# One buffer for h instead of two, and an eleventh row in the ring of gathered expert rows

## The diff under test

The ring of gathered rows has eleven places instead of ten, so a gather is issued once the row eleven places back has been used. The two buffers of h become one, and the first step that writes it waits until every earlier block's h has been copied into the accumulator. The SBUF taken is the same.

```diff
-RING = 10
+RING = 11
...
-        h2 = sb("h2", [P, 2, D])
+        h2 = sb("h2", [P, D])
...
-                        src = h2[:, part(l, b), :]
+                        src = h2[:]
...
-                        act.activation(acc[:, cs], h2[:, part(l, b), cs], ACT.Copy).then_inc(h_placed, 1)
+                        act.activation(acc[:, cs], h2[:, cs], ACT.Copy).then_inc(h_placed, 1)
...
                 if kind == "ln_h":
-                    h = h2[:, part(l, b), :]
+                    h = h2[:]
                     if e == 0:
+                        if 3 * l + b > 0:
+                            v.wait_ge(h_placed, 2 * (3 * l + b))
                         normed(h, x[:, b, :])
```

## The computation

```python
def peer_ffn(h, wq, keys, u_tab, v_tab):
    ...
    experts = e1 * PEER_N_KEYS + e2
    gates = jax.nn.softmax(best_s, axis=-1).astype(h.dtype)
    ...
    def block(args):
        xb, eb, gb = args
        u = jnp.take(u_tab, eb, axis=0)
        act = jax.nn.gelu(jnp.einsum('td,tkd->tk', xb, u))
        return jnp.einsum('tk,tkd->td', gb * act, jnp.take(v_tab, eb, axis=0))

def trunk_layer(x, cond, rope, ctx, lp, lambda_init, alpha):
    mod = jax.nn.silu(cond) @ lp['w_mod'] + lp['b_mod']
    sh1, sc1, g1, sh2, sc2, g2 = jnp.split(mod[:, None, :], 6, axis=-1)
    h = layer_norm(x) * (1.0 + sc1) + sh1
    mix, own_ctx = mixers(h, rope, ctx, lp, lambda_init)
    x = layer_norm(alpha * x + g1 * mix, lp['ln1_g'], lp['ln1_b'])
    h = layer_norm(x) * (1.0 + sc2) + sh2
    ff = peer_ffn(h, lp['peer_wq'], lp['peer_keys'], lp['peer_u'], lp['peer_v'])
    x = layer_norm(alpha * x + g2 * ff, lp['ln2_g'], lp['ln2_b'])
    return x, own_ctx
```

## The kernel as it stood

| what | value |
|---|---|
| time, median of three runs (lowest, highest) | 2815.97 us (2802.0, 2817.86) |
| the profiled execution's own time, its span | 2809.33 us, 2807.5 us |
| busy: TensorE, VectorE, GpSimd, ScalarE | 63%, 60%, 52%, 9% |
| DMA moved | 1010.06 MB, mean 360 GB/s |
| share of the 16 DMA engines: gathers, other loads | 73.7%, 18.4% |
| first gather issued | 257.1 us |
| gathers of u rows, of v rows | 768, 768 |
| weight tiles loaded (wq, mod, win, wout) | 48, 48, 32, 24 |
| share of the chain that ended last: VectorE, TensorE, DMA | 32%, 28%, 28% |

### Profiler output for the unedited kernel

One profiled execution on the slowest core, in us unless ns is written; L12 is line 12 of the kernel. 1 busy time (PEld: TensorE's weight loads), 2 busy tenths in 40 slices (PEclk: granted clock), 3 DMA queues, 4 the chain that ended last, 5 costly groups with the idle time before them and its releaser, 6 DMA issues.

```text
span 2807.5 us, 24172 instructions
## 1 busy us (share of the span) xinstructions
PE 1758.1 (63%) x8141; PEld 937.5 (33%) x8141; DVE 1670.6 (60%) x4099; ACT 265.3 (9%) x770; POOL 1469.6 (52%) x1541
## 2 busy tenths in 40 slices
PE   6875271799685487552689835298857558800476
PEld 2545061344254232141335334154424423300111
DVE  1236888525798742468813587953579854399401
ACT  1211000310021000000100000130002100000000
POOL 0002353555566466455645654455567656777674
PEclk9877685799855699776599967569985579955799
DMA  7556797889999999999999989689999999999997
GB/s 266 200 186 228 293 373 265 316 325 411 384 410 377 352 411 409 396 406 367 401 405 385 412 333 397 237 335 391 402 389 409 385 380 410 405 394 410 410 410 316
DMA packets 256425, 1010.06 MB, mean 360 GB/s; under 512 B 28912, under 2 KB 30592, under 8 KB 240944
## 3 DMA queue, kind: packets, MB, share of 16 engines
q0 software_dynamic: 221184, 805.40, 73.7%
q1 hardware_dynamic: 33344, 202.08, 18.4%
q10 hardware_dynamic: 1776, 1.05, 0.1%
HBM read 1005.80 MB, written 2.62 MB: 359 GB/s over the span
## 4 chain that ended last, share of the span: by engine, by line
DVE 32%; PE 28%; DMA 28%; POOL 6%; issue 4%; ACT 1%; ACTq 0%; SPq 0%; DVEq 0%; POOLq 0%
DVE expert L1177 19%; DMA expert<-in_experts,eidx_t 15%; PE acc L738 13%; DMA expert<-in_experts,eidx 11%; POOL expert L493 6%; PE mmb L702 4%; PE mmb L535 3%; PE mmb L570 2%; PE mmb L650 2%; PE ob L680 1%; DMA wt<-in_w_mod 1%; PE mmb L560 1%; PE trb L657 1%; DVE neg_max L1052 1%; DVE small L939 1%
## 5 line engine op out<-in xcount | busy, mean ns | idle before, releaser
L493 POOL DMA_INDIRECT expert<-in_experts,eidx x768 | 732.8, 954 | 799.7 <-DVE dots L1177 418.5
L493 POOL DMA_INDIRECT expert<-in_experts,eidx_t x768 | 734.8, 957 | 514.0 <-PE acc L738 329.5
L1177 DVE CUSTOM_DVE_ANT_0 expert<-expert,acc 128x1024 f32<-128x1024 f32 x768 | 904.4, 1217 | 98.5 <-DMA expert<-in_experts,eidx 84.7
L738 PE MATMUL acc<-expert,strip 128*32 128x512 f32 x3072 | 750.5, 622 | 160.2 <-DMA expert<-in_experts,eidx_t 154.6
L738 PEld LDWEIGHTS acc<-expert,strip 128*32 128x32 f32 x3072 | 177.9, 112 | 633.8 <-issue 616.9
L1110 DVE MAX8 router<-router 128x8 f32<-128x128 f32 x96 | 23.4, 285 | 306.6 <-ACT router L755 305.8
L702 PE MATMUL mmb<-hT,wt 128*128 128x128 f32 x1536 | 191.7, 285 | 13.4 <-ACT router L755 8.2
L702 PEld LDWEIGHTS mmb<-hT,wt 128*128 128x128 f32 x1536 | 183.1, 199 | 50.4 <-issue 36.7
L535 PE MATMUL mmb<-wt,csT 128*2 128x256 f32 x768 | 187.9, 405 | 17.5 <-DMA wt<-in_w_mod 17.3
L650 PE MATMUL mmb<-area 32*128 32x384 f32 (+5 forms) x240 | 137.9, 699 | 67.5 <-ACT area L863 63.0
L560 PE MATMUL mmb<-wt,hT 128*128 128x244 f32 x768 | 171.0, 387 | 8.2 <-DMA wt<-in_w_win 5.5
(11 more groups left out here) (162 smaller groups left out, 1632.1 us busy)
## 6 DMA issues: line engine op xcount, KB each, us to landing
wt<-in_w_wq SPq DMA_DIRECT2D x48, 1152.0 KB, 8.3
wt<-in_w_mod SPq DMA_DIRECT2D x48, 1024.0 KB, 7.9
wt<-in_w_win SPq DMA_DIRECT2D x32, 976.0 KB, 8.0
wt<-in_w_wout SPq DMA_DIRECT2D x24, 1024.0 KB, 8.0
rows<-mod_scratch SPq DMA_DIRECT2D x32, 512.0 KB, 7.2
rows<-in_ln SPq DMA_DIRECT2D x24, 512.0 KB, 6.7
expert<-in_experts,eidx POOLq DMA_INDIRECT x768, 9.6
expert<-in_experts,eidx_t POOLq DMA_INDIRECT x768, 8.9
```

The lines of the kernel that those rows point to most:

```text
L493: pool.indirect_dma_start(expert[:, g % RING, :], None, table, bass.IndirectOffsetOnAxis(at, 0)).then_inc(landed[g % RING], 16)
L738: m = pe.matmul(acc[at:at + 32, cs], strip[:, i, 32 * c:32 * c + 32], expert[:, (g + i) % RING, cs], start=c == 0, stop=False, skip_group_ ...
L1177: v.tensor_tensor_reduce(expert[:, r, :], expert[:, r, :], acc[:], 1.0, 0.0, ALU.mult, ALU.add, dots[:, k:k + 1]).then_inc(dot_ready, 1)
```

## Timing with the edit

The kernel now needs 0.77% less time.

The changed kernel takes 2788.43 us (median of six runs, 2782.29 to 2792.97), the kernel before 2811.05 us in the runs beside it (2802.0 to 2817.86). The ratio is 0.9923 with an interval of 0.9902 to 0.9944: faster by 0.77%, some 23 us. The profiled execution took 2789.64 us, with a span of 2787.8 us (before: 2807.5 us).

The account below looks back on a forecast made before the run. The prediction took the DMA engines as the limit for most of the time in the expert-row gathers. 14 dips x 1.28 us = 18 us, so 2,816 - 18 = 2,798 us, with 2,775 to 2,815 us as the range.

Parts of the forecast that it names:

- the main cause: In the expert-row gathers, an eleventh row lets the queue run 1.28 us longer into each dip; 18 us in all.
- DMA time in the dips: After the first gather, engines run dry for 2 or 3 us while GpSimd's ring is full; 1.28 us saved each.
- 14 in full: Of an estimated 15 to 20 short dips, 14 count fully: 14 x 1.28 = 18 us.
- The saturated stretches gain nothing: In 1000 to 1150 us DMA is busy throughout at 410 GB/s; in the final stretch at most one row is won.
- The single h buffer is free: Its wait, for the block before's copy into the accumulator, costs nothing visible: VectorE already waited before that block's first dot product.
- that the dips are those in which VectorE does other steps: GpSimd's ring is full while VectorE does other steps, so DMA runs dry; these dips were to give the 18 us.
- that another row changes little where VectorE sets the pace: In 420 to 500 and 1700 to 1800 us, some 43 us of idle DMA; VectorE's own work sets the pace.
- that at most some 85 us of transfer time could be won after the start: 1,010 MB at 410 GB/s needs 2,463 us of the 2,807.5 us span; about 260 us lie before the first gather.
- The way to a slower kernel: Deeper gather queue delays weight loads: 30 of 152 tile loads awaited 1.28 us longer, no dip filled, about 2,854 us.

## Afterwards

### Why the prediction was right

The prediction was 2,798 us, 18 us faster, within 1%, in a range of 2,775 to 2,815 us. The median came to 2788.43 us against 2811.05 us, a ratio of 0.9923 (0.9902 to 0.9944): the direction, the size and the main cause hold. Two of its steps do not, and one bound was mis-sized. That the size came out so near is in part luck.

- **The main cause, as forecast: one gather more in flight or landed when the ring is full.** With everything of the change kept (one h buffer, eleven places) but each gather waiting again for the row ten places back, the ratio to the kernel before was 1.0003 (0.9985 to 1.002); with the earlier issue it was 0.9923. A lead of nine gave 1.0123, of twelve 0.9871. The time follows the lead; nothing else of the change shows beyond the first interval.
- **Its mechanism, as forecast: DMA time in the dips.** From the first gather on the DMA engines stood idle for 158.7 us with ten rows and 142.8 us with eleven, in the profiled executions. That is 15.9 us less, where the work from the first gather on became 17.6 us shorter. Against the kernel with eleven places and each gather waiting for the row ten places back, whose trace had the mean clock of the change (0.788 and 0.787; the kernel before had 0.781), it is 13.2 us (156.0 to 142.8) where 16.8 us were gained. At 1.28 us a gather 15.9 us are 12.4 dips; the prediction counted 14 in full, an estimate of 18 us that rests on no row that counts them.
- **The saturated stretches gain nothing, as forecast.** Between 1000 and 1150 us the kernel before moved 410 GB/s, the changed one 411 over the same work; the last 150 us or so of v rows ran at 409 GB/s with a lead of nine and 410 with twelve, two gathers every 2.56 us in each.
- **The single h buffer is free, as forecast.** The trace of the changed kernel shows nothing that waited for the copy of h into the accumulator, and the ratio of 1.0003 above includes this buffer.
- **Wrong: that the dips are those in which VectorE does other steps.** The prediction read them from GpSimd's waits for dot products alone. With the extra row of lead only for u rows, which VectorE uses up, the ratio was 0.9967 (0.9953 to 0.9982); only for v rows, which TensorE uses up, 0.9975 (0.9962 to 0.9987). TensorE pauses the v rows as VectorE pauses the u rows, and the row pays at both: in the traces of the kernel before and of the change the parts of the blocks in which u rows are used up became 11.8 us shorter in sum and those of the v rows 6.4 us. So VectorE's part alone was worth two thirds of the 18 us that were put down to it, and the v rows, which the sum left out, made up the rest: that is the luck in the size.
- **Wrong: that another row changes little where VectorE sets the pace.** In the two stretches named for this, of 80 and 100 us, with VectorE busy for 89% and 85% of the time before, the DMA share rose from 0.72 to 0.74 and from 0.79 to 0.82, so idle DMA fell from 0.28 x 80 + 0.21 x 100 = 43.4 us to 0.26 x 80 + 0.18 x 100 = 38.8 us: 4.6 us, three to four gathers. VectorE's own pace does not change, as the prediction had it, but the row so fetched is not awaited later, where DMA is the limit. Around a dip at 935 us, in a stretch in which VectorE hardly rested either, its steps were 3.9 us earlier than in the kernel before on both sides, and 5.4 us earlier at the end of the v rows behind it, with 0.8 MB more moved ahead of these v rows and 1.0 MB less left to move with them.
- **Mis-sized: that at most some 85 us of transfer time could be won after the start.** It was taken as the span less 1,010 MB at 410 GB/s less 260 us, as if nothing moved in the first 260 us; but in the first 255 us DMA moved 207 GB/s on average. The idle DMA time behind the first gather was 158.7 us. The bound did not enter the sum. It made the ring look nearer to its end than it is: with a twelfth row the kernel took 2767.73 us.
- **The way to a slower kernel did not open.** A deeper gather queue was to hold up weight tiles; their median from issue to landing (the four kinds of tile) went from 8.3, 7.9, 8.0 and 8.0 us to 8.4, 8.0, 8.1 and 8.1 us, with twelve rows it was 8.3, 7.9, 8.0 and 8.0 us again, and TensorE waited 32.1 us for weight tiles in all before and 30.5 us after. The Trainium skill, DMA: Bandwidth & Descriptors, section "Issuing engines are not separate DMA queues", says that transfers issued by different engines run on the same 16 DMA engines and interleave; these medians agree with interleaving, as a tile that had to queue behind every gather in flight would land 1.28 us later with one more.

Not settled: how much a twelfth row adds. By the ratios it is 0.5% of the time (0.9923 to 0.9871, with intervals that overlap). From the first gather on the profiled execution with twelve rows is 20.3 us shorter than with eleven, and only 8.7 us of that are idle DMA time; the rest shows as less busy time for the same bytes, and one execution can't tell this from its spread. Nor is it settled why the v rows' parts became 7.2 us longer in the trace when only the u rows had the extra row of lead.

### To carry to other kernels

Where a prefetch ring feeds a consumer that pauses, read the ring's worth from the idle time of the DMA engines behind the first load, stretch by stretch, and not from the mean share. Here a row of lead was worth about one transfer time at the pause looked at closely (1.3 us of idle DMA, a gather being 1.28 us), and it paid because a stretch that DMA limits came behind. A stretch that is limited by compute counts too, as rows are stored up there for the next. The Trainium skill, Perfetto Trace Analysis, section "Optimization Strategy", says that consistent bubbles on the engine that should be saturated can mean too little SBUF for the next tile; the trace agrees: 4 KB more per partition for the ring, found by halving a buffer whose second half could go without loss (a ratio of 1.0003), took 15.9 us out of 158.7 us of idle DMA time.

### What the runs showed of the hardware

The rate of the full gather queue was flat in the lead: with 9 to 12 rows of 128 x 4 KB in flight or landed it was 409 to 410 GB/s over 150 us in the last v rows, while the median from issue to landing, taken over all v gathers, grew from 7.8 us (nine) over 8.9 and 10.3 us (ten and eleven) to 11.2 us (twelve). With the queue full, a longer one made each gather land later and moved no more bytes. The issue of the first gather, before which the ring plays no part, lay between 247.2 and 261.0 us in the profiled executions of the seven kernels. A difference of some microseconds between two spans need therefore not be the change's, and the start is best left out when traces are compared.
